# A layer step on eight cores: the q projection with weight blocks held in the array instead of rows of x

### Which function is being tuned?

```python
h = x @ w_in + b_in                       # D_MODEL = 2048, one combined projection
u, z_pool, q, kv, g_nsa, z_nsa, g_mrg = jnp.split(h, SPLIT_IDX, axis=-1)
...                                       # q: 1024 columns = 8 heads x 128
y_pool = pool_mix(u, ...)                 # trailing means, per-group map
o_nsa = nsa_attend(q, ..., gates)         # compressed, selected and window branches
a = (y_pool * silu(z_pool)) @ w_up_pool
b = (o_nsa * silu(z_nsa)) @ w_up_nsa
h = (g_mrg[:, :, 0] * a + g_mrg[:, :, 1] * b) @ w_out
return layer_norm(ALPHA * x + h, ln_g, ln_b)
```

### What was edited?

The eight q units become tiles of 128 channels by all 2048 rows of the weights, as the kv units are. For each of 16 blocks, w high is held in the array while x high and x low stream past it together (2 x 66 columns), then w low is held and x high streams (66 columns). Each q unit is now a chunk of its own, with results by channel, so the two q chunks' copies to `nat` and transposes go. In their place ScalarE moves one half of the bank, with bias, to `qT`, and VectorE adds the other half, for every unit. The two banks still alternate, now at every q unit.

```diff
+SWAPPED = ("q",)
-PARTS = {"q": 4, "gn": 1, ...
+PARTS = {"q": 1, "gn": 1, ...
+NAT_NO = [sum(v[0] not in SWAPPED for v in TURNED[:m]) for m in range(len(TURNED))]
...
+            def turned_product(u, bank):
+                high, low = high_of(u), low_of(u)
+                whole = bank[:, 0:2 * NR].rearrange("p (h r) -> p h r", h=2)
+                pe.wait_ge(lo_done, SPLIT_NO[u] + 1)
+                for k in range(KD):
+                    wh, wl = high[:, k * P:(k + 1) * P], low[:, k * P:(k + 1) * P]
+                    if k == 0:
+                        pe.matmul(whole, wh, xo[:, k, :, HALO - 1:NX], start=True, stop=False)
+                    last = pe.matmul(bank[:, 0:NR], wl, xo[:, k, 0, HALO - 1:NX], start=False, stop=False)
+                    if k > 0:
+                        last = pe.matmul(whole, wh, xo[:, k, :, HALO - 1:NX], start=False, stop=(k == KD - 1))
+                last.then_inc(unit_used, 1)
...
-                if n in TURN_AT:
+                if n in TURN_AT and TURN_AT[n][1][0] not in SWAPPED:
                     turn_chunk(*TURN_AT[n])
...
-                    product(u, *rows_of.get(kind, (xo, kept)), pb[BANK[m]])
+                    if kind in SWAPPED:
+                        turned_product(u, pb[BANK[m]])
+                    else:
+                        product(u, *rows_of.get(kind, (xo, kept)), pb[BANK[m]])
...
+            def keep_low(u):
+                m = CHUNK_NO[(u[0], u[1])]
+                used(act, u)
+                if m == 0:
+                    act.wait_ge(const_in, 96)
+                at = BIAS_AT[u[0]] + u[1]
+                act.activation(qT[:, u[1], :], pb[BANK[m]][:, NR:2 * NR], ACT.Identity, bias=bias[:, at:at + 1]).then_inc(low_kept, 1)
...
-                    keep_chunk(u)
+                    (keep_low if u[0] in SWAPPED else keep_chunk)(u)
...
             def post(m, u):
                 kind, c = u[0], u[1] // PARTS[u[0]]
+                if kind in SWAPPED:
+                    dve.wait_ge(low_kept, m - NAT_NO[m] + 1)
+                    dve.tensor_tensor(places[kind][:, c, :], pb[BANK[m]][:, 0:NR], places[kind][:, c, :], ALU.add).then_inc(posted, 1)
+                    return
...
-    ... "q": column_chunks(w, C_Q, 2), ...
+    ... "q": column_tiles(w, C_Q, 8), ...
```

More of the change, by code:

```diff
@@ L137 @@
 FIN = [(0, 0, KD), (1, 0, KD), (2, 0, KD), (3, 0, KD // 2), (3, KD // 2, KD // 2)]
-PARTS = {"q": 4, "gn": 1, "u": 4, "zp": 4, "zn": 4, "ga": 4, "gb": 4, "a": 2, "b": 2, "out": 4}
+SWAPPED = ("q",)
+PARTS = {"q": 1, "gn": 1, "u": 4, "zp": 4, "zn": 4, "ga": 4, "gb": 4, "a": 2, "b": 2, "out": 4}
 CHUNK = 512
@@ L261, in build @@
         kv_a, kv_b = sem("kv_a"), sem("kv_b")
-        nat_done, turned, posted = sem("nat_done"), sem("turned"), sem("posted")
+        nat_done, turned, posted, low_kept = sem("nat_done"), sem("turned"), sem("posted"), sem("low_kept")
         const_in, page_in, idx_ready = sem("const_in"), sem("page_in"), sem("idx_ready")
@@ L518, in last_product @@
                 last.then_inc(unit_used, 1)
+            def turned_product(u, bank):
[10 more added lines that the diff above has]
+                last.then_inc(unit_used, 1)
             def turn_chunk(m, u):
                 n, tiles, width = (NX if u[0] == "u" else NR), (1 if u[0] == "gn" else 4), (GATES if u[0] == "gn" else P)
-                pe.wait_ge(nat_done, m + 1)
-                if m == 0:
+                t = NAT_NO[m]
+                pe.wait_ge(nat_done, t + 1)
+                if t == 0:
                     pe.wait_ge(const_in, 96)
                 for i in range(tiles):
-                    last = pe.transpose(pb[BANK[m]][0:width, i * n:(i + 1) * n], nat[0:n, m % 2, i * width:(i + 1) * width],
+                    last = pe.transpose(pb[BANK[m]][0:width, i * n:(i + 1) * n], nat[0:n, t % 2, i * width:(i + 1) * width],
                                         ident[0:n, 0:n])
@@ L794, in keep_chunk @@
                 used(act, u)
-                if m >= 2:
-                    act.wait_ge(turned, m - 1)
-                act.activation(nat[0:n, m % 2, 0:width], pb[BANK[m]][0:n, 0:width], ACT.Copy).then_inc(nat_done, 1)
+                t = NAT_NO[m]
+                if t >= 2:
+                    act.wait_ge(turned, t - 1)
+                act.activation(nat[0:n, t % 2, 0:width], pb[BANK[m]][0:n, 0:width], ACT.Copy).then_inc(nat_done, 1)
+            def keep_low(u):
[5 more added lines that the diff above has]
+                act.activation(qT[:, u[1], :], pb[BANK[m]][:, NR:2 * NR], ACT.Identity, bias=bias[:, at:at + 1]).then_inc(low_kept, 1)
             def sigmoid_hidden(n):
@@ L827, in queries @@
                 used(act, ("kv", 11))
-                chunk_posted(act, "q", 1)
+                chunk_posted(act, "q", 7)
                 act.activation(qs[:, :, :], qT[:, :, O_COLS], ACT.Copy, scale=SCALE).then_inc(q_ready, 1)
@@ L1227, in post @@
                     dve.wait_ge(ml_done, c - 1)
-                dve.wait_ge(turned, m + 1)
+                dve.wait_ge(turned, NAT_NO[m] + 1)
                 if kind == "gn":
@@ L1332 @@
     w, b = np.asarray(w_in)[0], np.asarray(b_in)[0]
-    tiles = {"kv": column_tiles(w, C_KV, 12)[KV_ORDER], "q": column_chunks(w, C_Q, 2), "u": column_chunks(w, C_U, 2),
+    tiles = {"kv": column_tiles(w, C_KV, 12)[KV_ORDER], "q": column_tiles(w, C_Q, 8), "u": column_chunks(w, C_U, 2),
              "zp": column_chunks(w, C_ZP, 2), "zn": column_chunks(w, C_ZN, 2), "ga": column_chunks(w, C_GA, 4),
```

### What does the profiler show before the change?

The page is one execution under the profiler, slowest core; times in us unless marked ns, Lnnn a source line. Parts: engine busy times, 40 slices in busy tenths (PEclk is TensorE's granted clock), DMA queues, the critical chain, the costliest instruction groups (busy, mean ns, idle before and its releaser), DMA issues.

```text
span 558.5 us, 7930 instructions; the slowest of 8 cores (540.3 to 558.5 us)
## 1 busy us (share of the span) xinstructions
PE 498.4 (89%) x3036; PEld 367.0 (66%) x3036; DVE 333.4 (60%) x345; ACT 263.8 (47%) x221; POOL 121.0 (22%) x110
## 2 busy tenths in 40 slices
PE   0899978999399999999999969999999999799970
PEld 0896857887296887978789635664565456465570
DVE  1665525260536464465716767778779567687883
ACT  3546233250425443333433666586367656576621
POOL 2028900037200001010000880006482010000002
PEclk9999997999699999999999989999999999899995
DMA  8999987694858696986855999995799979999901
GB/s 237 311 296 288 286 188 239 193 309 144 229 190 259 208 291 119 237 277 176 279 140 185 277 311 337 339 316 194 231 286 303 348 227 255 341 331 343 342 5 38
DMA packets 22508, 138.27 MB, mean 248 GB/s; under 512 B 3822, under 2 KB 3966, under 8 KB 7394
## 3 DMA queue, kind: packets, MB, share of 16 engines
q1 hardware_dynamic: 17592, 124.09, 70.6%
q0 software_dynamic: 4880, 13.69, 10.0%
HBM read 136.56 MB, written 2.31 MB: 249 GB/s over the span
## 4 chain that ended last, share of the span: by engine, by line
PE 71%; DMA 13%; DVE 4%; another core or an unknown queue 3%; issue 3%; ACT 3%; DVEq 1%; SPq 0%; ACTq 0%
DMA raw<-units 13%; PE bank L502 11%; PE bank L503 11%; PE bank L504 11%; PE bank L487 8%; PE bank L488 8%; PE bank L489 8%; DVE raw_r L926 3%; ACT hi L772 2%; PE bank L542 2%; PE bank L645 1%; PE bank L671 1%; PE bank L706 1%; PE bank L618 1%
## 5 line engine op out<-in xcount | busy, mean ns | idle before, releaser
L926 DVE TENSOR_TENSOR raw_r<-raw,hi 128x2048 fp32r<-128x2048 f32 (+1 forms) x110 | 247.1, 2254 | 118.9 <-ACT hi L772 117.6
L772 ACT ACTIVATE hi<-raw 128x2048 fp32r<-128x2048 f32 (+1 forms) x110 | 206.3, 1884 | 150.5 <-DMA raw<-units 116.8
L487 PE MATMUL bank<-xall,hi 128*128 128x256 f32 (+1 forms) x384 | 110.8, 289 | 19.6 <-DVE raw_r L926 19.6
L502 PE MATMUL bank<-hi,xo 128*66 128x512 f32 (+2 forms) x272 | 106.4, 393 | 8.7 <-DVE raw_r L926 8.7
L489 PE MATMUL bank<-xall,raw_r 128*128 128x256 f32 (+1 forms) x384 | 110.1, 287 | 0.0
L488 PE MATMUL bank<-xall,hi 128*128 128x256 f32 (+1 forms) x384 | 110.0, 287 | 0.0
L504 PE MATMUL bank<-raw_r,xo 128*66 128x512 f32 (+2 forms) x272 | 104.6, 387 | 0.6 <-issue 0.6
L503 PE MATMUL bank<-hi,xo 128*66 128x512 f32 (+2 forms) x272 | 104.9, 387 | 0.0
L487 PEld LDWEIGHTS bank<-xall,hi 128*128 128x128 f32 x384 | 74.6, 194 | 20.4 <-issue 19.8
L488 PEld LDWEIGHTS bank<-xall,hi 128*128 128x128 f32 x384 | 74.8, 195 | 0.3
L489 PEld LDWEIGHTS bank<-xall,raw_r 128*128 128x128 f32 x384 | 74.3, 193 | 0.0
(11 more groups left out here) (254 smaller groups left out, 581.4 us busy)
## 6 DMA issues: line engine op xcount, KB each, us to landing
raw<-units SPq DMA_DIRECT2D x112, 1024.0 KB, 16.9
raw<-x_all SPq DMA_DIRECT2D x4, 1028.0 KB
raw<-units SPq DMA_DIRECT2D x2, 512.0 KB, 14.2
raw<-x_own SPq DMA_DIRECT2D x1, 640.0 KB
gain_b<-ln POOLq DMA_DIRECT2D x1, 528.0 KB, 8.9
shift_b<-ln POOLq DMA_DIRECT2D x1, 528.0 KB, 14.3
xnat<-x_nat POOLq DMA_DIRECT2D x1, 528.0 KB, 20.5
y<-xnat SPq DMA_DIRECT2D x4, 130.0 KB
```

Source lines behind the costliest of these rows:

```text
L487: pe.matmul(out, wh, xall[:, 0, k, cols], start=(k == 0), stop=False)
L502: pe.matmul(out, x[:, k, 0, rows], high[:, cs], start=(k == 0), stop=False)
L772: act.activation(h, r, ACT.Copy).then_inc(hi_done, 1)
L926: dve.tensor_tensor(lo, r, h.bitcast(F32), ALU.subtract).then_inc(lo_done, 1)
```

### What were the times without the change?

| | us |
|---|---|
| median of 3 runs | 555.25 |
| the profiled execution: its span on the slowest core, core 3 | 558.5 |
| TensorE busy (3036 matmuls) | 498.4 |
| VectorE busy | 333.4 |
| ScalarE busy | 263.8 |
| 58 to 70 (unit kv2): TensorE busy, DMA share | 11.92, 0.95 |
| 70 to 87 (q5, q6, q7, gn and a wait): TensorE busy, DMA share | 11.64, 0.92 |
| 200 to 320: TensorE busy | 119.41 |

### Faster or slower?

Run time went up by 3.7%.

The kernel takes 577.02 us (median of 5 runs) instead of 555.25, a ratio of 1.0369 with a 95% interval of 1.0307 to 1.0432: 21.8 us slower. Two of the five executions, the profiled one (584.64 us) among them, were slowed on one die, so times are compared by the medians of the undisturbed executions (here 576.34 us), and of the profiled one core 3, on the other die, is read, except for the page and one group of rows.

The account below looks back on a forecast made before the run. TensorE was taken to set the pace from q0 to kv2. A 5.5 us late kv2 plus 2.9 us for gn made 8.4 us, less 1 to 2 us if kv3's transfer meets less traffic: 562 us, range 557 to 567.

Parts of the forecast that it names:

- the price of a q unit, 3.7 us: In each q unit on TensorE: 32 loads of 128 columns at 0.115 us, 0.9 us more than before.
- the loss from q0 to the start of kv2: Between q0 and kv2: dearer q units plus waits for banks make kv2 start near 63.6 us, 5.5 us late.
- Each q unit waits until the one two before it is posted, behind a split: From q2 on: VectorE posts behind the next unit's split, about 5 us; two units take 3.7 + 5, one 4.3 us.
- The gn unit no longer runs inside the wait for kv3's data: Before kv3: gn waits for q6's posting behind kv3's split, so its 48 matmuls add 2.9 us.
- The loss of q5 to q7 hides in the wait for kv3's data: Between kv2 and kv3: the wait, 12.27 us after kv2's end, absorbs the extra time of q5 to q7.
- A lost microsecond is not recovered later: After kv3: TensorE is busy 119.41 of 120 us, so delay there passes into the kernel's time.
- The way to the other side: In q units: a 128-column load costs 60 ns, a unit about 2.1 us, kernel 553 us; chance of faster 0.07.

### Why was the prediction wrong?

The direction was right and the size was not: 562 us was forecast, with a range of 557 to 567, and 577.02 us was measured. The step that failed is the price of a q unit, 3.7 us: it holds at the full TensorE clock only, and no term stood for a lower one.

The main cause of the loss is the clock granted to TensorE. A q unit of the new form loads 128 weight columns 32 times and streams only 198 columns a pair of loads; within the first two such units, with TensorE busy all the time, the granted clock goes from 1.0 to 0.50, and it comes back only within the next kv unit. At the full clock a q unit takes 3.6 us, at half 6.8 us. With the same loads but 256 columns streamed behind each (q is then made from other rows of x), the clock stayed at 1.0 in the q units and the kernel took 563.48 us instead of 576.34, 12.9 us less for more work. That is net of a wait for PSUM banks that the slow units had hidden; with the q units posted one unit earlier in both kernels, the wide streams and the clock that they hold separate 557.02 us from 577.79, 20.8 us. What is left over the kernel before is small (ratio 1.0058, 1.0001 to 1.0114). It isn't there yet at the end of kv3, which comes at 100.7 us with wide streams and early posting, 1.0 us earlier than before. Where it arises was not traced.

Point by point:

- A q unit takes 3.7 us, 32 loads of 0.115: right as the price at 2.4 GHz (3.6 us in the first q unit), and the step that failed, because it carried a price read at the full clock into a stretch where that clock isn't granted. The prediction had no term for the clock. The term mis-sized is the loss from q0 to the start of kv2 and in q5 to q7: the five q units that run mostly at half clock (q2 to q4, q6, q7) take up to 3.2 us more each, kv2, which begins at half clock, 13.7 us instead of 11.8 on core 3, and gn 5.4 us instead of 2.9. On core 3 kv2 starts 14.3 us late (72.42 against 58.08), where 5.5 had been forecast, and in the mean of the cores kv3 ends 19.0 us late, where the forecast was 6.4 to 8.4.
- Each q unit waits until the one two before it is posted, behind a split, which paces them at 4.3 us: the order in the program was read rightly, but in the measured kernel the wait hardly occurs, 0.7 us in all on core 3 and at most 2.4 us on any core. Posting one unit earlier changed nothing that can be told there (577.79 us against 576.34). The wait became real once the clock was held: with wide streams two q units took 3.8 + 5.3 = 9.1 us, where 8.7 had been forecast, and the early posting took the kernel from 563.48 to 557.02 us. So the banks would have cost some 6 us, and the slower units hid them.
- The gn unit no longer runs inside the wait for kv3's data: the forecast blocked it behind kv3's split. What happened is that the wait itself disappeared, as q5 to gn lasted 21.7 us on core 3 (86.17 to 107.83), against the 12.27 us that kv3's transfer had taken before.
- The loss of q5 to q7 hides in the wait for kv3's data: it could at 3.6 us a unit, not at 6 to 6.8.
- A lost microsecond is not recovered later: for the slowest core it came out so, 19.0 us at the end of kv3 in the mean and 21.8 us in the kernel's time, but not for every core. Core 3 was 20.4 us late at the end of kv3 (120.89 against 100.53), and its span only 5.6 us longer (564.1 against 558.5). From 130 to 200 us its TensorE had been busy for 60.7 of 70 us before and was busy for 70.0 after, so waits that had stood there took up part of the loss. On core 0 nothing was recovered: 18.6 us late at the end of kv3, its span grew by 23.3. That TensorE was busy for 119.41 of 120 us from 200 us on said nothing of those waits. Why the time of the slowest core grew by as much as 21.8 us all the same was not traced.
- The way to the other side, faster if a 128-column load cost what one of 66 columns does: with loads of 66 columns (the q channels past 66 then miss most of their sum) a q unit took the forecast 2.1 us at first, but the kernel still took 566.9 us, 1.8% slower than before. TensorE then waited 10.0 us in all for the posting on core 0, and the clock fell too. It was not a way to a faster kernel in this order of work.

That 563.5 us, the time with wide streams, is close to the forecast 562 is in part luck: the pace of the q units came out as reckoned for a TensorE at 2.4 GHz, but kv3 ended 5.3 us late there (107.2 against 101.9 on the same six cores) and not 6.4 to 8.4. Streams widened by less than this were not tried. Nor is it shown which property of the stretch lowers the clock. Wide streams over the same loads, read from another tile of x, hold it; that is all that the runs settle.

The Trainium skill ("TensorE: Matmul & The Clock Gate", section "Part 1: The HAM clock gate") says that the clock follows how busy the array has been of late and names idleness as what lowers it. The trace agrees in the two levels, 1.2 and 2.4 GHz, but not in idleness as what lowers it: with the early posting, core 3's engine was busy for all of the 29 us from 43 to 72 us, and its granted clock went from 1.00 to 0.50. Here the measurement decides.

### What carries over to other kernels?

Before turning a product round so that weights are held and a narrow activation streams, price it at both clock levels. Behind the same loads, 198 streamed columns a pair ran at a granted clock of 0.50 here and 512 at 1.00, and a TensorE shown as 100% busy, loads included, can be running at 1.2 GHz. Read the granted clock in each stretch beside the busy share. When outputs become smaller and more frequent, look as well at which engine's program order frees the bank, and post the result ahead of the next long operation rather than behind it; but expect to see that gain only once nothing slower hides it.

### What was unexpected of the hardware?

- The granted clock fell from 1.0 to 0.50 in a stretch where TensorE was busy without a break (core 3, with the early posting: 4.00 of 4 us at 1.00, 4.50 of 4.5 at 0.55, then 20.50 of 20.5 at 0.50), and rose to 1.0 within unit kv2, which streams 256 or 258 columns a load.
- Streaming more cost less than nothing: 16 pairs with 2 x 256 columns took 3.8 us, 16 pairs with 132 + 66 columns 6.8 us, behind the same loads.
- At half clock, weight loads slow down with the matmuls: a pair, which its two loads set at the full clock (0.22 us with loads of 128 columns, 2 x 0.067 us with loads of 66), went from 0.22 to 0.43 us.
